# One transfer of 2 MB for each expert's down matrix, in place of two of 1 MB

## The chip, the core and the metric

The kernel runs on one core of a Trainium2 chip. The metric is device time in microseconds (us) from the start of the program to its end, as a median over runs. Engines are called by the profile's names: PE is TensorE (PEld its weight loads), DVE is VectorE, ACT is ScalarE, POOL is GpSimd, and SP is SyncE, which here issues nearly all transfers. The DMA engines are 16.

## The reference

The program is two blocks over 512 tokens of width 1024: a first block of two layers (hybrid mixers and a gated feed-forward), and a second block of two layers, each with mixers and a mixture of experts. The change touches the mixture of experts alone. Each token goes to 2 of 32 experts; an expert has a gate and an up matrix of 1024 x 512 and a down matrix of 512 x 1024, all float32, so 2 MB each:

```python
# for each token and each of its two experts e, with gate weight g
hidden = silu(x @ moe_w_gate[e]) * (x @ moe_w_up[e])     # 512 features
y     += g * (hidden @ moe_w_down[e])                    # 1024 features
```

## The kernel before

The expert phase (`expert_phase`, L2703 on) runs once in each layer of the second block. It walks over *spans*. A span is one load of an expert's three matrices with one or two *halves* of 64 token rows that use them: most spans have one half, five are wide and have two. `walk` (L2632) does the first spans one after another, then a loop of a fixed number of turns with two spans each, of which only as many are entered as the routing needs (the others are passed over), and then the last two spans outside of the loop.

The weights come in pieces of 1 MB, 8 KB in each of 128 partitions (`Weights.SLOT`, 2048 floats). An expert has six places: `UP_SLOTS` = 4 for the two halves of gate and up (first 512 input features, then the others), and `DOWN_SLOTS` = 2 for the two halves of the down matrix. There are two sets of places, for even and odd spans (`parity`); some of the up places lie in the older buffer `w_raw`, all down places in `expert_w_late`. Each place has its own semaphore in `loaded`. Inside a piece, partition p holds `k` consecutive rows of the matrix: `"o (p k) n -> p (o k n)"` with k = 2 for a down half (`KDN` = 2, rows of 4 KB) and 4 for a gate or up half (`KU` = 4, rows of 2 KB). Which hidden features lie in which partition follows from this, so the tokens' features must be turned in the same order: `features` (L2697) gives the columns for a turn, with a step of `tiles`.

The order of the work is written out by hand, in `step(n)` on each engine, and the two orders match:

- SP, in step n, loads the first gate and up halves of span n when TensorE has used those of span n-2 (`first_used`), then the second halves (`up_done`), then both down halves of span n-1 when the down products of span n-3 are done (`down_done`). In the loop and after it, it then stores finished rows. All of these go through one queue.
- TensorE, in step n, does the first half of the up products of span n (L2876), turns the hidden rows of span n-1 (L2885), does the second half of the up products, turns the token rows of the next span (L2852), and does the down products of span n-1 (L2902).

The down products wait for their halves one at a time, each in front of the products that read it:

```python
for r in range(DOWN):
    if h.n == s.halves[0].n:
        pe.wait_ge(loaded[weights.place(s.parity, UP + r)], s.loads())
    for k in range(KDN):
        kk = KDN * r + k
        for c in range(2): ...
```

ACT applies silu and copies the turned hidden rows, DVE multiplies with the up part and scales the results, and POOL gathers token rows and, for the first spans, scatters results.

Of the kernel before, what the change touches and what calls it, by code (L numbers as in the profile page):

```python
# [14 lines left out]
P = 128  # L15
# [142 lines left out]
class Weights:  # L158
# [17 lines left out]
    def load(self, eng, upto=None):  # L176

        while self.issued < min(upto or len(self.loads), len(self.loads)):
            s = self.issued
            if s >= self.RING:  # L180
                eng.wait_ge(self.split, s - self.RING + 1)
            raw = self.G["w_raw"][:, s % self.RING, :]
            for col, n, step, src in self.loads[s]:
                at = col % step
                to = raw[:, col - at:col - at + n * step].rearrange("p (k n) -> p k n", k=n)
                eng.dma_start(to[:, :, at:at + src.shape[2]], src).then_inc(self.loaded[s % self.RING], 16)
            self.issued += 1
# [1459 lines left out]
D_EXP = 512  # L1647
TOP_E = 2
HALF = P // 2
# [982 lines left out]
def walk(eng, further, step):  # L2632


    for n in range(FIXED):
        step(n)
    more = further()
    with eng.Fori(0, FURTHER) as j:
        with eng.If(more > j):
            for odd in range(2):  # L2640
                step(FIXED + odd, j)
    for odd in range(2):
        step(FIXED + odd, more, last=(odd == 1))
    step(FIXED + 2, more, end=True)
    return more


UP_SLOTS, DOWN_SLOTS = 4, 2
PLACES = UP_SLOTS + DOWN_SLOTS
EARLY = Weights.RING  # L2650
KU = KD // 2
KDN = D_EXP // P // DOWN_SLOTS


class ExpertWeights:
# [31 lines left out]

    def load(self, sp, r, parity, e):

        name, part = (("moe_w_gate_2", 0), ("moe_w_up_2", 0), ("moe_w_gate_2", 1), ("moe_w_up_2", 1), ("moe_w_down_2", 0), ("moe_w_down_2", 1))[r]  # L2690
        tiles = KU if r < UP_SLOTS else KDN
        k0 = part * tiles * P
        sp.dma_start(self.room(parity, r),
                     self.d[name][self.i, bass.ds(e, 1), k0:k0 + tiles * P, :].rearrange("o (p k) n -> p (o k n)", p=P)
                     ).then_inc(self.loaded[self.place(parity, r)], 16)
# [7 lines left out]
def expert_phase(nc, i, G, weights, router):  # L2703
# [5 lines left out]
    with Phase(nc, f"expert{i}") as ph:  # L2709
# [5 lines left out]
        hid = ph.sb("hidden", [HALF, 2, D_EXP])  # L2715
# [23 lines left out]
        ps, ident, d = G["ps"], G["ident"], G["d"]  # L2739
# [7 lines left out]
        def further(eng):  # L2747

            def read():
                eng.wait_ge(chain.table_set, 1)  # L2750
                return eng.value_load(G["block_table"][0:1, TABLE - 1:TABLE], min_val=0, max_val=FURTHER)
            return read
# [90 lines left out]
        @block.tensor  # L2843
        def _(pe):
            def rows_ready(h):
                pe.wait_ge(rows_loaded[h.parity], h.turns(16, 2))
                if h.n >= 2:
                    pe.wait_ge(x_copied, h.at(-1))

            def turn_rows(h):  # L2850
                for k in range(KD):
                    last = nc.tensor.transpose(rows_bank(h)[:, k * HALF:(k + 1) * HALF],  # L2852
                                               weights.features(xg[h.parity], k, KU), ident[0:HALF, 0:HALF])
                last.then_inc(rows_turned, 1)

            def hidden_ready(h):
                pe.wait_ge(hidden_done, h.at(1))
                if h.n >= 2:
                    pe.wait_ge(hidden_copied, h.at(-1))

            def up_part(s, part, ready, following):
                for w in range(2):
                    pe.wait_ge(loaded[weights.place(s.parity, 2 * part + w)], s.loads())
                for h in s.halves:
                    if part == 0:
                        pe.wait_ge(x_copied, h.at(1))
                        if h.n >= 2:
                            pe.wait_ge(hidden_done, h.at(-1))
                    for k in range(KU):
                        kk = KU * part + k  # L2870
                        for w in range(2):
                            if (h, k, w) == (s.halves[-1], KU - 1, 1):
                                for f in following:
                                    ready(f)
                            out = up_bank(h)[HALF * (1 - w):HALF * (2 - w), :]
                            last = nc.tensor.matmul(out, xT[:, h.parity, kk, :], weights.view(s.parity, 2 * part + w)[:, k, :],  # L2876
                                                    start=(kk == 0), stop=(kk == KD - 1))
                    if part == 1:
                        last.then_inc(up_done, 1)
                if part == 0:  # L2880
                    last.then_inc(first_used, 1)

            def turn_hidden(h):
                for k in range(D_EXP // P):
                    last = nc.tensor.transpose(hidden_bank(h)[:, k * HALF:(k + 1) * HALF],  # L2885
                                               weights.features(hid[:, h.parity, :], k, KDN), ident[0:HALF, 0:HALF])
                last.then_inc(hidden_turned, 1)

            def down(s, h, following):
                pe.wait_ge(hidden_copied, h.at(1))  # L2890
                if h.n >= 2:
                    pe.wait_ge(y_done, h.at(-1) * 2)
                for r in range(DOWN):
                    if h.n == s.halves[0].n:
                        pe.wait_ge(loaded[weights.place(s.parity, UP + r)], s.loads())
                    for k in range(KDN):
                        kk = KDN * r + k
                        for c in range(2):
                            if (kk, c) == (D_EXP // P - 1, 1):
                                for f in following:  # L2900
                                    hidden_ready(f)
                            last = nc.tensor.matmul(down_bank(h)[HALF * c:HALF * (c + 1), :], hT[:, h.parity, kk, :],  # L2902
                                                    weights.view(s.parity, UP + r)[:, k, c * BANK:(c + 1) * BANK],
                                                    start=(kk == 0), stop=(kk == D_EXP // P - 1))
                last.then_inc(down_done, 1)

            def step(n, j=None, last=False, end=False):
                this, before = Span(n, j), Span(n - 1, j)
                earlier = before.halves if n >= 1 else []
                following = [] if last or end else Span(n + 1, j).halves  # L2910
                if not end:
                    up_part(this, 0, hidden_ready, earlier)
                for h in earlier:
                    turn_hidden(h)
                if not end:
                    up_part(this, 1, rows_ready, following[:1])
                for h in following[:1]:
                    turn_rows(h)
                for h in earlier:
                    down(before, h, this.halves if last else [])  # L2920
                for h in following[1:]:
                    rows_ready(h)
                    turn_rows(h)

            chain.on_tensor(pe)
            rows_ready(Span(0).halves[0])
            turn_rows(Span(0).halves[0])
            walk(pe, further(pe), step)
# [1359 lines left out]
```

## Time and profile before

| what | value |
|---|---|
| median of 3 runs | 3058.25 us |
| lowest and highest run | 3056.32 and 3062.69 us |
| the profiled execution's own time | 3062.78 us |
| its span (first to last instruction) | 3060.9 us |
| mean granted TensorE clock | 0.952 of full speed |
| PE busy | 2758.2 us, 90% of the span |
| DVE busy | 1666.9 us, 54% |
| DMA | 654.79 MB, mean 214 GB/s |

The page's slices cut the span into 40 equal parts of 76.5 us; a digit is the busy share of a slice in tenths. In the rows of windows, each line is one stretch of the span: its length, the busy time and the instruction count of each engine, the granted TensorE clock, the mean busy share of the 16 DMA engines, and the rate. The share counts a packet's whole time in the stretch where it began, so it can come out a little above 1. "Landing" is when a transfer's semaphore is complete, counted from its issue. In a timeline row, the bracket at the end is the idle time of the engine before it and what ended it; "issue" means that the profile shows nothing that it waited for.

### The profile page before, as it was taken

The numbers are of one execution on the slowest core, as the hardware profiler recorded it, in microseconds if no ns is written. First come the engines' busy times: TensorE is split into PE (matmuls) and PEld (weight loads), VectorE is DVE, ScalarE is ACT, GpSimd is POOL, SyncE is SP. The second block draws the span as 40 slices with busy tenths as digits, with TensorE's granted clock in tenths as the row PEclk, the third lists the DMA queues.
The fourth block names the chain that finished last, engine by engine and source line by source line (L and its number), as shares of the span: only waits on it lengthen the run. The fifth ranks groups of instructions, "written<-read, shape, count | busy, mean of one in ns | idle before, by whom it ended". The sixth has DMA issues, their size and how long they took to land. (4 is left out here: it accounts for less than half of the span.)

```text
span 3060.9 us, 35761 instructions
## 1 busy us (share of the span) xinstructions
PE 2758.2 (90%) x13310; PEld 1836.7 (60%) x13310; DVE 1666.9 (54%) x2357; ACT 678.1 (22%) x1198; POOL 459.2 (15%) x307
## 2 busy tenths in 40 slices
PE   9988999999988999977996999985898986999984
PEld 7777788877777888854774434332675673333331
DVE  5576898565575998565886222113478753221113
ACT  1243211021233111046232000002335520000001
POOL 0120112311100113300000111101234101111101
PEclk9998999999989999988997999997999997999997
DMA  5132665324232664336226999998322328999997
GB/s 192 56 138 69 219 224 177 110 69 160 91 114 90 220 220 152 110 118 175 70 76 239 390 409 407 407 405 308 113 69 79 118 95 350 402 403 406 406 420 278
DMA packets 243567, 654.79 MB, mean 214 GB/s; under 512 B 26015, under 2 KB 142731, under 8 KB 190668
## 3 DMA queue, kind: packets, MB, share of 16 engines
q1 hardware_dynamic: 231820, 629.44, 55.5%
q0 software_dynamic: 11584, 23.16, 2.3%
q8 instruction: 104, 1.70, 0.2%
q14 instruction: 59, 0.48, 0.0%
HBM read 615.71 MB, written 52.48 MB: 218 GB/s over the span
## 5 line engine op out<-in xcount | busy, mean ns | idle before, releaser
L2876 PE MATMUL bank<-expert_w_late,expert_x_turned 128*64 128x512 f32 x1552 | 365.3, 616 | 32.7 <-DMA expert_w_late<-in_moe_w_up_dram 28.9
L153 PE MATMUL bank<-first_XH,first_w_high 128*128 128x512 f32 (+1 forms) x944 | 370.2, 392 | 0.1
L154 PE MATMUL bank<-first_XL,first_w_high 128*128 128x512 f32 (+1 forms) x944 | 363.4, 385 | 0.0
L155 PE MATMUL bank<-first_XH,first_w_low 128*128 128x512 f32 (+1 forms) x944 | 363.2, 385 | 0.0
L2968 DVE TENSOR_TENSOR expert_hidden<-expert_silu,bank 64x512 f32<-64x512 f32 x68 | 46.2, 679 | 500.5 <-ACT expert_silu L2944 500.4
L233 DVE TENSOR_TENSOR first_w_low<-w_raw,first_w_high 128x2048 fp32r<-128x2048 f32 (+2 forms) x94 | 287.1, 3054 | 3.2
L2876 PEld LDWEIGHTS bank<-expert_w_late,expert_x_turned 128*64 128x64 f32 x1552 | 113.9, 141 | 233.7 <-issue 230.8
L2902 PE MATMUL bank<-expert_w_late,expert_hidden_turned 128*64 128x512 f32 x1088 | 246.2, 597 | 1.3 <-ACT expert_hidden_turned L2938 1.3
L2982 DVE TENSOR_TENSOR expert_y<-bank,expert_y_gain 64x512 f32<-64x512 f32 x136 | 93.6, 688 | 234.3 <-PE bank L2902 157.2
L153 PEld LDWEIGHTS bank<-first_XH,first_w_high 128*128 128x128 f32 x944 | 179.7, 190 | 44.4 <-issue 9.8
L154 PEld LDWEIGHTS bank<-first_XL,first_w_high 128*128 128x128 f32 x944 | 179.9, 191 | 36.9 <-issue 2.9
L155 PEld LDWEIGHTS bank<-first_XH,first_w_low 128*128 128x128 f32 x944 | 179.5, 190 | 34.9
L231 DVE CAST first_w_high<-w_raw 128x2048 fp32r<-128x2048 f32 (+2 forms) x94 | 111.6, 1188 | 162.1 <-PE bank L155 136.8
L2876 PE MATMUL bank<-w_raw,expert_x_turned 128*64 128x512 f32 x624 | 148.6, 626 | 22.1 <-issue 15.1
L2814 POOL DMA_INDIRECT expert_x_rows<-h_rows,slot_token x68 | 67.5, 993 | 668.4 <-PE bank L2852 613.6
L2938 ACT COPY expert_hidden_turned<-bank 128x256 f32<-128x256 f32 x68 | 25.3, 372 | 587.0 <-PE bank L2885 585.9
L2902 PEld LDWEIGHTS bank<-expert_w_late,expert_hidden_turned 128*64 128x64 f32 x1088 | 73.7, 136 | 128.0 <-issue 122.8
L1577 POOL TENSOR_TENSOR ffn_hidden<-ffn_gate,ffn_conv 128x512 f32<-128x512 f32 x44 | 92.3, 2098 | 378.9 <-DVE ffn_conv L1511 378.9
L1472 ACT ACTIVATE ffn_conv<-bank,ffn_taps 128x512 f32<-128x512 f32 x88 | 68.5, 780 | 362.0 <-PE bank L155 361.9
L153 PE MATMUL bank<-first_w_high,ffn_hidden_high 128*128 128x512 f32 x352 | 139.6, 397 | 1.6 <-DVE first_w_low L233 1.6
L153 PE MATMUL bank<-first_w_high,first_XH 128*128 128x512 f32 x320 | 131.5, 411 | 10.5 <-PEq L119 9.7
L154 PE MATMUL bank<-first_w_low,ffn_hidden_high 128*128 128x512 f32 x352 | 139.2, 395 | 0.0
(563 smaller groups left out, 4888.0 us busy)
## 6 DMA issues: line engine op xcount, KB each, us to landing
expert_w_late<-in_moe_w_down_dram SPq DMA_DIRECT2D x116, 1024.0 KB, 21.6
expert_w_late<-in_moe_w_gate_dram SPq DMA_DIRECT2D x87, 1024.0 KB, 21.2
expert_w_late<-in_moe_w_up_dram SPq DMA_DIRECT2D x87, 1024.0 KB, 23.6
ffn_mod_w<-in_ada_w_dram SPq DMA_DIRECT2D x48, 1024.0 KB, 4.9
w_raw<-in_w_up_dram SPq DMA_DIRECT2D x88, 512.0 KB, 6.6
w_raw<-in_moe_w_gate_dram SPq DMA_DIRECT2D x29, 1024.0 KB, 17.9
w_raw<-in_moe_w_up_dram SPq DMA_DIRECT2D x29, 1024.0 KB, 20.1
w_raw<-in_w_down_dram SPq DMA_DIRECT2D x22, 1024.0 KB, 4.8
```

The lines of the kernel that those rows point to most:

```text
L153: nc.tensor.matmul(out, rounded(st[0]), rounded(mv[0]), start=start, stop=False)
L154: nc.tensor.matmul(out, rounded(st[0]), rounded(mv[1]), start=False, stop=False)
L155: return nc.tensor.matmul(out, rounded(st[1]), rounded(mv[0]), start=False, stop=stop)
L231: self.nc.vector.tensor_copy(rounded(high), raw).then_inc(self.high, 1)
L233: self.nc.vector.tensor_tensor(rounded(low), raw, high, ALU.subtract).then_inc(self.split, 1)
L1472: nc.scalar.activation(conv[:, i % 6, :], ps[i % BANKS][:, :], ACT.Identity, bias=taps[:, 3, ch:ch + 1], scale=taps[:, 2, ch:ch + 1]).then ...
L1577: nc.gpsimd.tensor_tensor(H[:, j, :], gate[:, j % 2, :], conv[:, (2 * j + 1) % 6, :], ALU.mult).then_inc(glu_done, 1)
L2814: pool.indirect_dma_start(xg[h.parity][:, :], None, G["h_dram"][:, :], bass.IndirectOffsetOnAxis(ap=G["slot_token"][0:HALF, h.row:h.row + ...
L2876: last = nc.tensor.matmul(out, xT[:, h.parity, kk, :], weights.view(s.parity, 2 * part + w)[:, k, :], start=(kk == 0), stop=(kk == KD - 1))
L2902: last = nc.tensor.matmul(down_bank(h)[HALF * c:HALF * (c + 1), :], hT[:, h.parity, kk, :], weights.view(s.parity, UP + r)[:, k, c * BANK: ...
L2968: nc.vector.tensor_tensor(hid[:, h.parity, :], sg[:, h.parity, :], up_bank(h)[0:HALF, :], ALU.mult).then_inc(hidden_done, 1)
L2982: nc.vector.tensor_tensor(y[:, h.parity, c * BANK:(c + 1) * BANK], down_bank(h)[at, :], gain[at, :], ALU.mult).then_inc(y_done, 1)
```

## The change

The two down halves of an expert are loaded by one transfer of 2 MB, 16 KB in each partition, into the two neighbouring places; its semaphore is that of the first place. Partition p then holds four consecutive rows of the down matrix (4p to 4p+3), and not two from each half, so the turn of the hidden rows takes its columns with a step of four. TensorE waits for the one semaphore in front of the first down product. `load` is still called for both places; the call for the second does nothing.

```diff
     def load(self, sp, r, parity, e):
 
+        if r >= UP_SLOTS:
+            n = self.place(parity, UP_SLOTS) - EARLY
+            if r == UP_SLOTS:
+                sp.dma_start(self.late[:, n:n + DOWN_SLOTS, :].rearrange("p s n -> p (s n)"),
+                             self.d["moe_w_down_2"][self.i, bass.ds(e, 1), :, :].rearrange("o (p k) n -> p (o k n)", p=P)
+                             ).then_inc(self.loaded[n + EARLY], 16)
+            return
...
             def turn_hidden(h):
                 for k in range(D_EXP // P):
                     last = nc.tensor.transpose(hidden_bank(h)[:, k * HALF:(k + 1) * HALF],
-                                               weights.features(hid[:, h.parity, :], k, KDN), ident[0:HALF, 0:HALF])
+                                               weights.features(hid[:, h.parity, :], k, D_EXP // P), ident[0:HALF, 0:HALF])
...
                 for r in range(DOWN):
-                    if h.n == s.halves[0].n:
+                    if h.n == s.halves[0].n and r == 0:
                         pe.wait_ge(loaded[weights.place(s.parity, UP + r)], s.loads())
```

On SP, the loads of one step of the expert phase before: two for gate and up, two more, and the two of the down matrix, each group behind its wait (the names in brackets are those under which the semaphores were first used).

```order
L2693 ISA [waits ffn0_high_done]
L2693 DMA expert_w_late<-in_moe_w_gate_dram 128x2048
L2693 DMA expert_w_late<-in_moe_w_up_dram 128x2048
L2693 ISA [waits bias_norm_mod_loaded0]
L2693 DMA expert_w_late<-in_moe_w_down_dram 128x2048
L2693 ISA
L2693 DMA expert_w_late<-in_moe_w_down_dram 128x2048
```

The same place on SP with the change:

```order
L2700 ISA [waits ffn0_high_done]
L2700 DMA expert_w_late<-in_moe_w_gate_dram 128x2048
L2700 DMA expert_w_late<-in_moe_w_up_dram 128x2048
L2693 ISA [waits bias_norm_mod_loaded0]
L2693 DMA expert_w_late<-in_moe_w_down_dram 128x4096
```

One transfer of 128 x 4096 stands where two of 128 x 2048 stood, behind the same wait; the loads ahead of it are the same.

On TensorE, the down products of a narrow span before, behind the turn of the next token rows; the second wait is for the second half of the matrix:

```order
L2852 MATMUL bank<-ident,expert_x_rows 128x64 x8
L2902 MATMUL bank<-expert_w_late,expert_hidden_turned 64x512 [waits project0_w_used,bias_norm_mod_loaded1,mix_out0_low_done]
L2902 MATMUL bank<-expert_w_late,expert_hidden_turned 64x512 x3
L2902 MATMUL bank<-expert_w_late,expert_hidden_turned 64x512 [waits project0_w_done]
```

The same place on TensorE with the change:

```order
L2859 MATMUL bank<-ident,expert_x_rows 128x64 x8
L2909 MATMUL bank<-expert_w_late,expert_hidden_turned 64x512 [waits project0_w_used,bias_norm_mod_loaded1,mix_out0_low_done]
L2909 MATMUL bank<-expert_w_late,expert_hidden_turned 64x512 x7
```

The wait in the middle is gone, and the eight products follow one wait, which stands where the first one stood. No instruction changes its place against the others.

## Rows read from the trace of the kernel before

**Rows 1.** The page's slices of the whole span, TensorE and DMA.

```profile
PE   9988999999988999977996999985898986999984
...
DMA  5132665324232664336226999998322328999997
```

**Rows 2.** Windows in phase one: PE, PEld, DVE, ACT, POOL, clock, DMA share, GB/s.

```profile
1700.00:1740.00 40.00, 40.00 (x198) 15.92 (x196) 8.65 (x13) 3.87 (x8) 3.78 (x5) 1.00 1.00 389
...
1860.00:1900.00 40.00, 39.38 (x193) 15.90 (x194) 9.34 (x14) 2.65 (x6) 7.66 (x9) 1.00 1.02 406
2020.00:2060.00 40.00, 33.14 (x148) 12.92 (x149) 7.97 (x12) 2.23 (x5) 2.83 (x3) 0.94 1.01 404
```

**Rows 3.** Windows in the second expert phase.

```profile
2680.00:2720.00 40.00, 40.00 (x198) 15.92 (x196) 8.36 (x13) 3.12 (x6) 7.53 (x8) 1.00 1.02 401
...
2920.00:2960.00 40.00, 35.09 (x164) 13.73 (x163) 6.59 (x10) 2.90 (x6) 2.83 (x3) 0.96 1.01 424
```

**Rows 4.** Waits from 1640 to 2150 us: total, times, longest.

```profile
PE bank L2876 <- DMA expert_w_late<-in_moe_w_up_dram: 11.7, 7, 2.7
...
PE bank L2902 <- ACT expert_hidden_turned L2938: 0.7, 1, 0.7
```

**Rows 5.** Waits from 2570 us to the end.

```profile
PE bank L2876 <- DMA expert_w_late<-in_moe_w_up_dram: 17.2, 10, 2.8
```

**Rows 6.** The page's DMA issues: size of each, median us to landing.

```profile
expert_w_late<-in_moe_w_down_dram SPq DMA_DIRECT2D x116, 1024.0 KB, 21.6
```

**Rows 7.** DMA packets from 1825 to 1843 us; then packets, MB, share of the SP queue.

```profile
DMA packets 1173, 7.59 MB, mean 421 GB/s; under 512 B 247, under 2 KB 247, under 8 KB 249
...
q1 hardware_dynamic: 1036, 7.56, 100.5%
```

**Rows 8.** DMA queue from 701 to 708 us, a load of constants.

```profile
q1 hardware_dynamic: 97, 3.03, 100.3%
```

**Rows 9.** DMA queue from 2155.5 to 2158.5 us, a load of modulation rows.

```profile
q1 hardware_dynamic: 79, 1.29, 103.2%
```

**Rows 10.** DMA queue from 2154 to 2159.5 us, the same load.

```profile
q1 hardware_dynamic: 136, 2.05, 94.3%
```

**Rows 11.** Tile expert_w_late, window 2041.9 to 2042.0: the one transfer in it.

```profile
L2693 SPq DMA_DIRECT2D expert_w_late<-in_moe_w_down_dram x1: 1657/1657/1657, 2041.7 to 2041.7; - x1
...
DMA to landing us min/median/max: 26.9/26.9/26.9
```

**Rows 12.** Timeline of TensorE at the end of phase one: start, length.

```profile
2068.60 3.65 PE L2902 MATMUL bank<-expert_w_late,expert_hidden_turned 128*64 128x512 f32 x16
2079.00 5.23 PE L2876 MATMUL bank<-w_raw,expert_x_turned 128*64 128x512 f32 x16 [6.75 <-issue]
...
2105.46 3.65 PE L2902 MATMUL bank<-expert_w_late,expert_hidden_turned 128*64 128x512 f32 x16 [0.65 <-ACT expert_hidden_turned L2938]
```

**Rows 13.** Tile expert_w_late, window 2093.9 to 2094.0: the last down transfer.

```profile
L2693 SPq DMA_DIRECT2D expert_w_late<-in_moe_w_down_dram x1: 336/336/336, 2093.8 to 2093.8; - x1
...
DMA to landing us min/median/max: 11.8/11.8/11.8
```

**Rows 14.** Timeline of TensorE at the end of phase two.

```profile
2986.99 3.65 PE L2902 MATMUL bank<-expert_w_late,expert_hidden_turned 128*64 128x512 f32 x16
2996.79 5.42 PE L2876 MATMUL bank<-w_raw,expert_x_turned 128*64 128x512 f32 x16 [6.15 <-issue]
...
3023.44 3.65 PE L2902 MATMUL bank<-expert_w_late,expert_hidden_turned 128*64 128x512 f32 x16 [0.65 <-ACT expert_hidden_turned L2938]
```

**Rows 15.** Lines L2885 and L2852, turns: duration ns min/median/max, first and last start.

```profile
L2885 PEld LDWEIGHTS bank<-ident,expert_hidden x272: 191/213/220, 1683.6 to 3022.4; 64*128 64x128 f32 x136
...
L2852 PEld LDWEIGHTS bank<-ident,expert_x_rows x544: 192/216/224, 1666.8 to 3007.2; 64*128 64x128 f32 x182
```

**Rows 16.** Tile expert_w_late over the whole span: all its transfers.

```profile
DMA to landing us min/median/max: 4.8/21.9/29.2
```

## The prediction

> **What bounds the kernel now.** I read the page's slices first, then windows inside the two expert phases, then the waits, then single transfers. The change touches only the expert phases, which are the two stretches in which the page's DMA digits stand at 9 without a break, about 1680 to 2105 us and about 2570 to 3020 us of the span [rows 1]. The windows say what limits them. In the first part of each phase TensorE is busy for 40.00 of 40 us while the DMA engines are full as well (share 1.00 to 1.02); in the second part TensorE drops to 33 to 35 us of 40 and the DMA share stays at 1.01 [rows 2, 3]. So the stream of weights never pauses, TensorE begins ahead of it and loses its lead, and from then on the stream sets the pace. The waits agree: TensorE waits 11.7 us in phase one and 17.2 us in phase two for up matrices, the last transfer of a pair that a product needs, and the down products on L2902 have no entry for a transfer at all; their one wait is 0.7 us for ScalarE [rows 4, 5]. A down transfer lands 21.6 us (median) after it is issued [rows 6], while 1 MB at the stream's 421 GB/s [rows 7] takes 2.5 us: more than eight transfers stand in the queue.
>
> Two prices follow. The time of a phase is the bytes ahead of a point, divided by the rate of the stream, and a cheaper transfer pays in full as long as the queue doesn't run dry. And whatever TensorE loses by waiting matters only where it reaches the end of the phase, or keeps a buffer so long that the queue runs dry.
>
> **The change part by part.** *Packets.* A down matrix is 2 MB. It went as two transfers of 128 rows of 8 KB, and goes as one of 128 rows of 16 KB; the bytes and their place in the stream stay. What can change is the time per byte. In a stretch of pure weight traffic the SP queue moved 1036 packets, 7.56 MB, at 100.5% of 16 engines' 18 us [rows 7]. That is 16 x 18 x 1.005 = 289.4 us of engine time for 7.56 MB / 8192 = 923 packets with data (the rest are small ones at the end of transfers): 313.5 ns each, ends included. Where the same queue loaded rows of 31 KB, 97 packets and 3.03 MB took 100.3% of 7 us [rows 8]: 16 x 7 x 1.003 / 97 = 1158 ns for 3.03 MB / 97 = 31,237 bytes. A straight line through both points is 13 ns and 0.0366 ns a byte, so 614 ns for 16 KB, against 627 ns for two of 8 KB. Each engine moves 8 such packets per matrix: 8 x 13 = 0.106 us saved. That is one end. The other is the only stretch with 16 KB packets, the load of one modulation row into all partitions: 79 packets at 103.2% of 3 us, 16 x 3 x 1.032 / 79 = 627 ns [rows 9], so no saving at all. The larger window around it is worse, 94.3% of 5.5 us for 2.05 MB or 125 packets, 664 ns each [rows 10]; that would be a loss of 8 x (664 - 627) = 0.30 us a matrix. I take 0.07 us, nearer to the line: the change reads 128 different rows, as the 31 KB load does, and not one row 128 times.
>
> *How many of them count.* There are 116 half transfers [rows 6], so 58 matrices, 29 a phase. In each phase two are loaded before the products start, and three land after TensorE has begun the last turn of its loop, from where its own chain of products runs to the end (below). That leaves 24 a phase: 48 x 0.07 = **3.4 us saved**.
>
> *The wait.* TensorE needed the first half of a matrix for its first eight products and the second half for the others, 3.65 / 2 = 1.8 us later; now it needs both at the start. In phase one's last loop turn, the second half was issued at 2041.7 us and landed 26.9 us later, at 2068.6 [rows 11], and the products started at 2068.60 [rows 12]. The last matrix was issued at 2093.8 and landed 11.8 us later, at 2105.6 [rows 13], and its products started at 2105.46 [rows 12]. So the second half is there within some 0.2 us of the time at which it will be needed. Phase two runs the same way, products at 2986.99 and 3023.44 [rows 14]. I count 0.1 us at each of the four: **0.4 us lost**. Elsewhere a late down product costs nothing, since TensorE waits for the next up matrix behind it (2.7 us the longest of 7) [rows 4]. Nor does the buffer go back too late: with 21.6 us of queue [rows 6] a delay of 0.2 us in an issue is covered a hundred times. If that cover were gone, the stream would stop for as long as TensorE waits.
>
> *SP and the rest.* SP issues 58 transfers fewer. SP waits for buffers for most of a phase, and its backlog is 21.6 us, so this is worth nothing; its stores of finished rows keep their place in the queue. The turned hidden rows are now read with a step of four elements and not two. The turns of token rows on L2852 already use four: their weight loads take 216 ns (median), those on L2885 213 ns [rows 15]. Four turns a half at 3 ns is nothing. The gap of 6.75 and 6.15 us before the last two experts, where TensorE passes over the unused turns of its loop [rows 12, 14], stays.
>
> The sum is -3.4 + 0.4 = -3.0 us. The profiled execution took 3062.78 us (span 3060.9), so 3059.8 for it; the median of the three runs stands 4.5 us below that execution, at 3058.25, which gives **3055.2 us**. What a measurement of this kernel can tell from no change is about 0.2%, 6.1 us, so the saving would be read as no difference.
>
> **A rule that says otherwise.** In this trace a 1 MB weight load needs 4.8 us to land when nothing is ahead of it [rows 16], and 2.5 us in the full stream [rows 7]. The Trainium skill, "DMA: Bandwidth & Descriptors", section on the anatomy of one DMA, gives each transfer a fixed cost of some 2 us beside its bytes, and advises fewer, larger transfers; its own fit was made on another issuing path. The trace agrees for a lone transfer (4.8 - 2.5 = 2.3 us), and not for a queued one, where that part lies beneath the next transfer. It makes the first rival.
>
> **The rivals.** *The fixed cost is paid per transfer even in the stream.* Then 48 transfers fewer save 48 x 2.3 = 110 us: 2948. Against it: at a DMA share of 1.00 to 1.02 [rows 2, 3] there are no 2.3 us holes between transfers to be saved. Chance 0.03.
>
> *Packets of 16 KB run slower than pairs of 8 KB* (slower than before). The place is the full stream, the price the 664 ns of the larger window [rows 10]: 48 x (0.30) = +14.2 us and the 0.4 of the waits, 3072.9. It decides from about 643 ns a packet, since 48 x 8 x 16 ns is the 6.1 us that can be measured. For it: this is the only stretch with packets of that size. Against it: the rows of 31 KB are faster per byte [rows 8], and a window inside the same load gives 627 [rows 9], so the excess sits at its edges. Chance 0.08.
>
> *The wait for the whole matrix reaches the end.* If TensorE came to its down products when only the first half was there, each of the four places named above would cost a full half, 2.5 us: +10 - 3.4 = +6.6, 3064.8. It needs TensorE over 2 us earlier against the stream than it is now [rows 11 to 14]. Chance 0.04.
>
> *Nothing changes.* The engines may cut a row of 16 KB into the pieces they used before, or the saving may be lost in a phase that TensorE bounds for longer than I read: 3058.3. Against the first: packets of 31 KB stand whole in the trace [rows 8]. Chance 0.21.
>
> **How the numbers follow.** The forecast has 0.64. Of it I give 0.15 to being read as faster: at the full 0.106 us it saves 5.1 us, and the runs of one kernel differ by 6.4 us (3056.32 to 3062.69). With the first rival that makes faster 0.18. Slower is the packet rival's 0.08 and 0.03 of the wait's 0.04: 0.11. The rest, 0.71, is no difference. The range goes from 5.1 us saved and 4 us of difference between runs (3049) to nothing saved, 0.4 us lost and a run 4.4 us above it (3063). It leaves out the packet rival at full price, the fixed cost, and most of the whole-half wait, 0.15 in all.
>
> **What would show it.** In the changed profile: 58 issues of 2048 KB; 16 KB packets at 605 to 627 ns in the stream; the same DMA share of 1.00 to 1.02; waits of the down products for a transfer appearing, of a few tenths of a us each at the two ends of each phase; the up waits in the second part about as before; both phases shorter by 1 to 2 us. Packets over 640 ns, a DMA share below 0.99 in the stream, or down waits of 2 us at the ends of the phases would make it wrong.

## The result and the profile after

| kernel | median us | lowest to highest | runs |
|---|---|---|---|
| before | 3060.47 | 3054.93 to 3063.42 | 20 |
| with the change | 3064.24 | 3058.45 to 3069.85 | 20 |

The ratio is 1.0014, 95% interval 1.0009 to 1.002. The kernel became slower by 2.8 to 6.1 us. The forecast was 3.0 us faster, 3055.2 us, and its range ended at 3063. (Over these twenty runs before itself stands 2.2 us above the 3058.25 of the three that the forecast began from.) The profiled execution of the changed kernel is one of the quickest of its twenty (3059.03 us), so its span can't be set against that of before; its parts can, with the clock kept in mind (last section).

The down transfers, as the page of the changed kernel lists them among the DMA issues (size of each, median us to landing):

```profile
expert_w_late<-in_moe_w_down_dram SPq DMA_DIRECT2D x58, 2048.0 KB, 24.0
```

There are 58 transfers of 2 MB where [rows 6] had 116 of 1 MB. Next, windows of the changed kernel at the same places of the phases as [rows 2, 3] (length, PE, PEld, DVE, ACT, POOL, clock, DMA share, GB/s):

```profile
1696.00:1736.00 40.00, 40.00 (x198) 15.93 (x196) 8.64 (x13) 3.87 (x8) 3.79 (x5) 1.00 1.00 389
1856.00:1896.00 40.00, 39.66 (x196) 16.10 (x197) 9.33 (x14) 2.69 (x6) 7.87 (x9) 1.00 1.01 404
2016.00:2056.00 40.00, 33.79 (x151) 13.29 (x152) 7.96 (x12) 2.33 (x5) 2.82 (x3) 0.94 1.02 406
2675.00:2715.00 40.00, 40.00 (x198) 16.25 (x198) 7.96 (x12) 3.50 (x7) 7.42 (x8) 1.00 1.02 406
2915.00:2955.00 40.00, 35.57 (x166) 14.11 (x164) 6.59 (x10) 2.90 (x6) 2.82 (x3) 0.96 1.01 427
```

Line for line they are the windows of before: TensorE full first, later 34 to 36 us of 40, DMA share 1.00 to 1.02. To price the stream, long windows of it serve best. Packets, MB and share of the SP queue, first in the kernel before, from 1720 to 1960 us and from 2600 to 2940 us:

```profile
q1 hardware_dynamic: 12717, 92.63, 95.1%
...
q1 hardware_dynamic: 18107, 130.92, 95.3%
```

and in the changed kernel, from 1716 to 1956 us and from 2595 to 2935 us:

```profile
q1 hardware_dynamic: 10630, 92.52, 95.0%
...
q1 hardware_dynamic: 15095, 131.05, 95.1%
```

In the first window that is 16 x 240 x 0.951 / 92.63 = 39.4 us of engine time per MB before, and 16 x 240 x 0.950 / 92.52 = 39.4 after; in the second 39.6 and 39.5. Some 2000 and 3000 packets fewer, and the same bytes in the same time. So nothing was saved in the stream, and nothing was lost. The records of the single packets say the same: in these windows one of 16 KB takes 645 and 646 ns on average (median 614), and two of 8 KB before took 644 and 646 (median 2 x 311).

What did change is at the very start of the phases, where no term of the prediction stood. The waits of TensorE for the first token rows of phases one and two, before:

```profile
PE bank L2852 <- DMA expert_x_rows<-h_rows,slot_token: 11.0, 1, 11.0
...
PE bank L2852 <- DMA expert_x_rows<-h_rows,slot_token: 9.6, 1, 9.6
```

and after (lines stand 7 higher in the changed kernel, so L2852 is L2859, L2876 is L2883, L2902 is L2909):

```profile
PE bank L2859 <- DMA expert_x_rows<-h_rows,slot_token: 12.6, 1, 12.6
...
PE bank L2859 <- DMA expert_x_rows<-h_rows,slot_token: 11.1, 1, 11.1
```

The rows come from POOL's first gather of the phase. Its own rows, for tile expert_x_rows in windows that hold this one gather (POOL's time for it, its issue, its landing), before, in phase one and in phase two:

```profile
L2814 POOL DMA_INDIRECT expert_x_rows<-h_rows,slot_token x1: 2172/2172/2172, 1657.5 to 1657.5; - x1
...
DMA to landing us min/median/max: 9.3/9.3/9.3
...
L2814 POOL DMA_INDIRECT expert_x_rows<-h_rows,slot_token x1: 2178/2178/2178, 2542.7 to 2542.7; - x1
...
DMA to landing us min/median/max: 7.9/7.9/7.9
```

and after:

```profile
L2821 POOL DMA_INDIRECT expert_x_rows<-h_rows,slot_token x1: 2168/2168/2168, 1651.5 to 1651.5; - x1
...
DMA to landing us min/median/max: 10.9/10.9/10.9
...
L2821 POOL DMA_INDIRECT expert_x_rows<-h_rows,slot_token x1: 2172/2172/2172, 2536.1 to 2536.1; - x1
...
DMA to landing us min/median/max: 9.5/9.5/9.5
```

POOL takes the same 2.2 us; the landing is 1.6 us later in each phase. TensorE has nothing else to do until it lands, so its first product starts later by that: (12.6 - 11.0) + (11.1 - 9.6) = **3.1 us** in all. What is on the DMA engines meanwhile are the two down matrices that SP loads ahead of the phase: in the changed kernel they are issued at 1640.5 and 1641.0 us and land at 1657.2 and 1663.8 us, on either side of the gather's landing at 1662.4.

The waits that the prediction did speak of, in the changed kernel from 2570 us to the end:

```profile
PE bank L2883 <- DMA expert_w_late<-in_moe_w_up_dram: 15.4, 9, 2.9
...
PE bank L2909 <- DMA expert_w_late<-in_moe_w_down_dram: 0.6, 2, 0.5
```

The wait for the whole matrix shows as 0.6 us in phase two and not at all in phase one. The profile of a later run of the same kernel (after_again, below) has more of it: 1.2 us once in phase one, and 1.4 in phase two, of which 1.12 stand ahead of the very last group of down products:

```profile
3028.71 3.65 PE L2909 MATMUL bank<-expert_w_late,expert_hidden_turned 128*64 128x512 f32 x16 [1.12 <-DMA expert_w_late<-in_moe_w_down_dram]
```

### The profile page after: what moved, and what is told of

The parts are those of the page before. It is cut to its first block and busy times, and to the rows that moved or that the text cites. A ratio compares the mean times of both kernels' runs of the same rounds, so it can differ in the third digit from the quotient of the medians.

```text
span 3057.2 us, 35595 instructions
## 1 busy us (share of the span) xinstructions
PE 2752.4 (90%) x13310; PEld 1833.5 (60%) x13310; DVE 1666.1 (54%) x2357; ACT 678.1 (22%) x1198; POOL 459.5 (15%) x307
## 5 line engine op out<-in xcount | busy, mean ns | idle before, releaser
L2883 PE MATMUL bank<-expert_w_late,expert_x_turned 128*64 128x512 f32 x1552 | 365.9, 617 | 34.7 <-DMA expert_w_late<-in_moe_w_up_dram 27.7
L2883 PEld LDWEIGHTS bank<-expert_w_late,expert_x_turned 128*64 128x64 f32 x1552 | 114.4, 141 | 236.6 <-issue 233.6
L2909 PE MATMUL bank<-expert_w_late,expert_hidden_turned 128*64 128x512 f32 x1088 | 246.2, 597 | 2.6 <-ACT expert_hidden_turned L2945 1.3
L2883 PE MATMUL bank<-w_raw,expert_x_turned 128*64 128x512 f32 x624 | 147.9, 623 | 19.5 <-issue 13.0
L2909 PEld LDWEIGHTS bank<-expert_w_late,expert_hidden_turned 128*64 128x64 f32 x1088 | 74.6, 136 | 129.0 <-issue 123.6
## 6 DMA issues: line engine op xcount, KB each, us to landing
w_raw<-in_moe_w_gate_dram SPq DMA_DIRECT2D x29, 1024.0 KB, 17.7
```

## The experiments

Four theories were set against each other. **Gather**: the packets of the first gather share each DMA engine with the initial down transfers and wait for one bulk packet in each turn, so larger bulk packets delay it. **Packet**: 16 KB packets take longer per byte in the stream. **Wait**: the wait for the whole matrix costs. **Made up**: a later start is hidden by the full stream. "Initial" are the two matrices loaded ahead of each phase; their `e` is a Python number, that of all others a register. In the table, the second column adds TensorE's waits for the first rows of both phases, as in the rows above (20.6 us before), and gives the difference to before. The third, also from the profiled run of each kernel, is the time from the issue of a phase's first gather to the end of its last down product, both phases together, as the difference to before (936.1 us). The fourth counts the phase starts, of two, at which TensorE's granted clock fell back once (last section). The last two are from all runs: the ratio of the times, with its interval, and the change that this makes of 3061 us.

| run | first rows, both phases us (to before) | phases, first gather to last product, to before us | clock falls | time to before us | ratio (95% interval) |
|---|---|---|---|---|---|
| before | 20.6 | 0 | 0 | 0 | 1 |
| hold_8 | 11.0 (-9.6) | -4.7 | 0 | -10.1 | 0.9967 (0.9955 to 0.9979) |
| hold_16 | 11.1 (-9.5) | -3.2 | 0 | -6.7 | 0.9978 (0.9967 to 0.9989) |
| start_2 | 18.6 (-2.0) | -0.8 | 0 | -4.6 | 0.9985 (0.9977 to 0.9994) |
| start_4 | 19.9 (-0.7) | -1.2 | 0 | -1.8 | 0.9994 (0.9984 to 1.0003) |
| wait_only | 20.7 (+0.1) | +4.9 | 1 | +1.2 | 1.0004 (0.9996 to 1.0013) |
| start_8 | 20.7 (+0.1) | +4.7 | 2 | +1.8 | 1.0006 (0.9995 to 1.0017) |
| start_16 | 23.8 (+3.2) | +5.7 | 1 | +2.1 | 1.0007 (0.9997 to 1.0016) |
| after_again | 22.9 (+2.3) | +8.5 | 2 | +4.3 | 1.0014 (1.0005 to 1.0022) |
| the change | 23.7 (+3.1) | +5.0 | 1 | +4.3 | 1.0014 (1.0009 to 1.002) |
| start_32 | 40.8 (+20.2) | +22.7 | 0 | +24.2 | 1.0079 (1.0065 to 1.0092) |

The third column has to be read with the fourth: wait_only and start_8, whose first rows came as before, are 4.9 and 4.7 us longer in their phases, with one fall and two, where the profiled run of before has none. A fall goes with some 2.8 us in phase one and 2.0 in phase two (an estimate, worked out in the last section). Less these, start_8 stands at -0.1, wait_only at 2.1, the change at 3.0, and start_16 and after_again at 3.7 us.

### Which matrices carry the cost: wait_only, start_8, start_16, after_again

All down loads in `load` go through one piece of code, with the number of transfers per matrix for the initial ones and for the others: 2 and 2 (wait_only), 2 and 1 (start_8), 1 and 2 (start_16). after_again is the change itself.

```diff
-            if r == UP_SLOTS:
-                sp.dma_start(self.late[:, n:n + DOWN_SLOTS, :]...)
+            pieces, half = 2 if isinstance(e, int) else 1, r - UP_SLOTS
+            rows = self.d["moe_w_down_2"][self.i, bass.ds(e, 1), :, :].rearrange("o (p h k) n -> p h (o k n)", p=P, h=pieces)
+            for h in range(pieces):
+                if (h > 0) == (half > 0):
+                    sp.dma_start(room[:, h * size:(h + 1) * size], rows[:, h, :]).then_inc(...)
```

TensorE waits for every piece ahead of the first down product. Expected of wait_only:

> Every down matrix again as two transfers of 1 MB with 8 KB packets; the new layout in the buffer and the wait for the whole matrix stay. Gather theory (the first gather of token rows of a phase shares the DMA engines with the initial down loads, and each of its packets waits behind one bulk packet, so bulk packets of 16 KB hold it up longer than those of 8 KB): the first gather lands 9.3 and 7.9 us after its issue as before, not 10.9 and 9.5; time within 0.5 us of before, 3 us or more under the change. Wait theory (the wait for the whole matrix is what costs): the 3.8 us over before stay, and the gathers don't matter. Packet theory (16 KB packets take longer per byte in the stream, 0.08 us a matrix over 48): as before, with the gathers at 9.3 and 7.9 not part of the reason; it can't be told from the gather theory by this run alone.

Of start_8:

> The change, but the two down matrices loaded ahead of each phase go as two transfers of 1 MB each (8 KB packets); the other 54 go as one of 2 MB. Gather theory: first gathers land after about 9.3 and 7.9 us, the first up product comes 1.6 us sooner after the gather's issue than in the change in each phase (11.4 and 10.1 us), time 3.1 us under the change, so 0 to 1 us over before. Packet theory: 54 of 58 matrices still have 16 KB packets, so 3.5 of the 3.8 us stay. Wait theory: all 3.8 us stay.

Of start_16:

> The opposite: only the two down matrices loaded ahead of each phase go as one transfer of 2 MB (16 KB packets), the other 54 as two of 1 MB. Gather theory: first gathers land after about 10.9 and 9.5 us, first up product 13.1 and 11.6 us after the gather's issue, time 3 us over before, like the change. Packet theory: 4 of 58 matrices have 16 KB packets, so 0.3 us over before. Wait theory: 3.8 us over before.

Of after_again:

> The change once more, on the same chip as the three others, as their measure: all theories expect 3.8 us (2.8 to 6) over before, first gathers landing after 10.9 and 9.5 us. If the gathers land here as before, or the difference is gone, the gather theory loses its ground.

Measured: the waits for the first rows in start_8, where 54 of 58 matrices have 16 KB packets,

```profile
PE bank L2862 <- DMA expert_x_rows<-h_rows,slot_token: 11.0, 1, 11.0
...
PE bank L2862 <- DMA expert_x_rows<-h_rows,slot_token: 9.7, 1, 9.7
```

and in start_16, where only the four initial ones have them:

```profile
PE bank L2862 <- DMA expert_x_rows<-h_rows,slot_token: 12.6, 1, 12.6
...
PE bank L2862 <- DMA expert_x_rows<-h_rows,slot_token: 11.2, 1, 11.2
```

The landings were 9.3 and 8.0 us in start_8, 9.3 and 7.9 in wait_only, 10.9 and 9.6 in start_16, 10.2 and 9.3 in after_again. The delay goes with the packets of the initial matrices and not with those of the other 54; that part of the gather theory is shown. The times are weaker. after_again repeats the cost, and the other three stand below it, but the intervals of the first three reach across each other: start_16 and start_8 stand 0.3 us apart, where the gather theory had 2 to 3. And wait_only does not exclude a cost of the wait of up to 4 us. Its profile has 14 waits of down products for a transfer, 5.5 us in all, where before has none; many stand shortly before a wait for an up matrix, which would have held TensorE anyway, but not all, and after_again's 1.12 us, shown with the result, is one that nothing follows. These four runs show where the delay comes from, not what it costs. That needed a larger delay, and a smaller one.

### Smaller packets ahead of a phase: start_4 and start_2

start_4 puts 4 for the initial pieces in the edit above. start_2 loads two half widths of each initial matrix:

```diff
+            if isinstance(e, int):
+                room = self.late[:, n:n + DOWN_SLOTS, :]....rearrange("p (k h n) -> p h k n", k=D_EXP // P, h=2)
+                rows = self.d["moe_w_down_2"][self.i, e, :, :].rearrange("(p k) (h n) -> p h k n", p=P, h=2)
+                sp.dma_start(room[:, r - UP_SLOTS, :, :], rows[:, r - UP_SLOTS, :, :]).then_inc(...)
```

> The change, but each of the two down matrices loaded ahead of a phase goes as four transfers with packets of 4 KB; the other 54 as one of 2 MB. Gather theory (each packet of the first gather waits for about five bulk packets in turn, 1.6 us for a doubling of the bulk packet from 8 to 16 KB): the first gathers land 0.8 us sooner than with 8 KB, after about 8.5 and 7.1 us, the first up product about 10.7 and 9.3 us after the gather's issue; time 1.5 us under before, if the stream's 16 KB packets cost nothing and the clock rises as it did before. Theory of a fixed delay (the gather waits for bytes, or for the end of the transfers in flight, and not for packets): 9.3 and 7.9 us, as with 8 KB.

> The change, but the two initial down matrices of a phase go as two transfers of 1 MB with packets of 2 KB. With 4 KB the first gathers landed after 9.1 and 7.4 us, with 8 KB after 9.3 and 7.9, with 16 KB after 10.2 to 10.9 and 9.3 to 9.6. Gather theory as it was stated (a fixed number of bulk packets ahead of the gather's): 2 KB would still shorten it, to 8.5 and 6.8 us at most. Theory with a fixed part (some 5 us of the delay beside a bulk stream does not depend on its packets; only the rise from 8 to 16 KB does): 9.0 to 9.2 and 7.1 to 7.4 us, as with 4 KB. Time in both cases 1 to 3 us under before, unless small packets hold up the bulk itself so long that the first down products wait.

The gathers landed after 9.1 and 7.4 us with 4 KB, and after 8.5 and 6.8 us with 2 KB. The 4 KB run missed its numbers (8.5 and 7.1) and led to the theory with a fixed part; the 2 KB run refuted that one (9.0 to 9.2 and 7.1 to 7.4) and met the older one at its bound. The delay falls with the packet all the way, though not in a straight line. start_2 is 1.8 to 7.0 us under before with the new layout, the wait for the whole matrix and 54 transfers of 2 MB all in place. So these three parts of the change cost nothing that its earlier start (2.0 us) does not outweigh; that it gains 4.6 and not 2.0 lies within the interval.

### The cost magnified: start_32

```diff
+            if r == UP_SLOTS and isinstance(e, int):
+                sp.dma_start(self.late[64 * parity:64 * parity + 64, n0:n0 + 2 * DOWN_SLOTS, :]...,
+                             self.d["moe_w_down_2"][self.i, bass.ds(e, 1), :, :].rearrange("o (p k) n -> p (o k n)", p=64)
+                             ).then_inc(self.loaded[n + EARLY], 16)
```

> The change, but each of the two initial transfers of a phase, still 2 MB, writes 64 partitions of 32 KB instead of 128 of 16 KB (the down rows of the first two experts get into each other's places, so that these two experts compute with the wrong down matrix; amounts of work and bytes stay; both waits for router rows stand ahead of the first of the two, where they end at once). It doubles the suspected cost. Gather theory: the first gathers land about 3 us later than with 16 KB, after 13 to 14 and about 12.5 us; first up product 15 to 16 and 14.5 us after the gather's issue; time 5 to 6 us over the change, about 9 us over before. Theory of a delay that depends on bytes in flight and not on packets: gathers after 10.9 and 9.5 us, time as the change, 3.8 us over before. Theory that a later start is made up in the stream: the gathers later, the time as the change.

The first rows came 20.2 us later than before, and the time rose by 24.2 us (19.9 to 28.2). The waits:

```profile
PE bank L2864 <- DMA expert_x_rows<-h_rows,slot_token: 20.4, 1, 20.4
...
PE bank L2864 <- DMA expert_x_rows<-h_rows,slot_token: 20.4, 1, 20.4
```

Beside the change it is 17.1 us more of delay and 19.9 us more time. So the delay is not made up in the stream: it arrives at the end in full.

Why it isn't made up stands in SP's program: the first loads of the loop wait until TensorE has used the first halves (`first_used`). TensorE's first up products of phase one and SP's first load behind them, in the kernel before and in start_32:

```profile
1668.91 5.47 PE L2876 MATMUL bank<-w_raw,expert_x_turned 128*64 128x512 f32 x16 [0.88 <-DVE expert_x_turned L2960]
1674.57 0.35 SPq L2693 DMA_DIRECT2D w_raw<-in_moe_w_gate_dram  x1
...
1675.20 5.45 PE L2888 MATMUL bank<-w_raw,expert_x_turned 128*64 128x512 f32 x16 [0.87 <-DVE expert_x_turned L2974]
1680.85 0.36 SPq L2705 DMA_DIRECT2D w_raw<-in_moe_w_gate_dram  x1
```

The load comes 5.7 us after the first product in both. By then the queue is empty: in before the last initial transfer landed at 1669.3 us, and from 1669.5 to 1674.5 SP's queue moved nothing. A later gather thus moves the whole stream. It also answers a rival that start_32 brings in itself, that its slower initial loads hold up the loads behind them: the second landed at 1675.1 us, before SP issued the next.
 The size of the delay was missed (landings of 18.7 and 18.8 us, not 13 to 14 and 12.5), because on 64 partitions a packet of 32 KB took not twice, but four times as long as one of 16 KB: 2561 ns against 611, the medians of the packet records while the gather is in flight. That makes the turns visible to the eye. Windows of the DMA packets in phase one of this run, at 1665.2 to 1666.2, 1667.0 to 1667.8 and 1667.8 to 1668.8 us; q1 is SP's queue, q0 POOL's:

```profile
q1 hardware_dynamic: 13, 0.43, 207.7%
q0 software_dynamic: 13, 0.00, 1.5%
...
DMA packets 0, 0.00 MB, mean 0 GB/s; under 512 B 0, under 2 KB 0, under 8 KB 0
...
q1 hardware_dynamic: 14, 0.46, 224.2%
q0 software_dynamic: 14, 0.00, 1.6%
```

In a microsecond 13 bulk packets start and 13 of the gather, all of 4 bytes; then nothing starts at all while the bulk packets run; 2.6 us later the next 14 and 14, and so again at 1670.4. The equal numbers fit engines that take one packet of the one queue, then one of the other. The Trainium skill has this in "DMA: Bandwidth & Descriptors", section on queues, rings and completion order: an engine goes round the queues for which it has work, a packet at a time, where a packet is some 9 to 17 descriptors. The runs agree with the going round. What they show of a turn is one packet record of the trace, the piece of one partition; how many descriptors a record holds, no run here shows. The length of a turn is then the time of one bulk packet, and the gather's delay counts the turns: (10.9 - 9.3) us / (0.611 - 0.309) us a packet = 5.3 in phase one and (9.5 - 7.9) / 0.302 = 5.3 in phase two between 8 KB and 16 KB, (18.7 - 10.9) / (2.561 - 0.611) = 4.0 and (18.8 - 9.5) / 1.950 = 4.8 up to 32 KB. Below 8 KB the count does not hold: the medians are 309, 161 and 88 ns, and the steps come out at 1.4 and 3.4 turns from 8 to 4 KB, and at 8.2 in both phases from 4 to 2 KB.

### No bulk beside the gather: hold_8 and hold_16

One line in SP's program, ahead of the initial down loads, in the kernel before (hold_8) and in the changed one (hold_16):

```diff
+            sp.wait_ge(rows_loaded[0], 16)
             for r in range(UP, PLACES):
                 weights.load(sp, r, 0, first)
```

> The kernel before (8 KB packets everywhere), with SP waiting for the landing of the first gather of a phase ahead of the four initial down transfers, so that nothing of them shares the engines with it. Gather theory: the first gather lands after some 4 us, like the third (3.85 and 4.11 us in the kernel before), first up product some 5 us sooner after the gather's issue in each phase (about 6.2 us), time 7 to 10 us under before. Rival: the delay of the gathers is made up in the full stream later, so the first product comes 5 us sooner and the time does not change by more than 1 us. Second rival: the held down matrices come too late for the first down products and for the first up loads of the loop behind them on SP; then part of the 10 us comes back as a wait for weights in the first 30 us of a phase.

> The change (16 KB packets everywhere) with the same wait on SP ahead of the two initial down transfers. Gather theory: with nothing in flight beside the first gather, the packet size stops to matter: gathers land as in the run with 8 KB packets and the same wait, and the time is within 1 us of that run. Packet theory (16 KB packets take longer in the stream): 3.5 us over that run. Wait theory (the wait for the whole matrix costs): 3.8 us over that run.

The waits of hold_8 for the first rows of both phases, and its waits for up matrices from 1700 to 2115 us:

```profile
PE bank L2853 <- DMA expert_x_rows<-h_rows,slot_token: 5.8, 1, 5.8
...
PE bank L2853 <- DMA expert_x_rows<-h_rows,slot_token: 5.2, 1, 5.2
...
PE bank L2877 <- DMA expert_w_late<-in_moe_w_up_dram: 13.8, 8, 2.8
...
PE bank L2877 <- DMA w_raw<-in_moe_w_up_dram: 4.7, 2, 3.1
```

With nothing beside them the gathers land after 4.1 and 3.5 us (4.0 and 3.7 in hold_16), so the packet size stops to matter there, as expected. (It moves on: the third gather, which now meets the bulk, lands after 8.8 and 8.7 us in hold_8 and after 10.0 and 10.2 in hold_16; TensorE has no wait for it.) **hold_8 takes 3051.55 us (median of 6 runs), 6.4 to 13.8 us under before: it beats both kernels.** hold_16 takes 3054.18. The made-up rival falls for this side too; the second rival holds in part: in phase one TensorE waits 18.5 - 14.0 = 4.5 us longer for up matrices than before (11.7 there for `expert_w_late`, [rows 4], and 2.3 for `w_raw`), since the held 4 MB now stand in the stream; from the first product to the last, phase one of the profiled run is 444.3 us long, before 440.2. By the two profiled runs the phases thus keep only about half of the 9.6 us (4.7 in the table), and by the runs' times all of it. The two profiled runs lie 11.5 us apart, and the other 6.7 stand outside of the phases, ahead of the first gather and between phase one and the gather of phase two. The hold touches neither stretch, and among the eleven profiled runs they spread by 6.5 and 7.8 us. So the profiled phases give the line 4.7 us and the times give it 10.1 (6.4 to 13.8); which is nearer stays open.

hold_16 is 3.4 us above hold_8 by the ratios, with intervals of 3 to 4 us on each side; in the phases of the profiled runs it is 1.6. The gather theory had expected no more than 1, so its number was missed, and 3.4 is next to what the packet and the wait theory gave (3.5 and 3.8). By time alone neither is excluded. That the packets cost nothing rests on the stream's engine time per MB above; that the wait does not cost all of it rests on its profile, where the down products wait 0.7 and 1.0 us for transfers.

## Why the prediction was wrong

**"Packets, 3.4 us saved": failed, measured 0.** By its median a 16 KB packet does run a little quicker than two of 8 KB (614 ns against 2 x 311 in the stream, 611 against 2 x 309 while the first gathers fly, within the forecast 605 to 627). But by the mean it does not (645 and 646 ns against 644 and 646), and per MB the full stream needs the same engine time. The prediction's own sign, packets over 640 ns, would have misled: the pairs of before stood there too. The straight line through [rows 7, 8] took the 13 ns that it gave to each packet for a price; in this stream it is not one. The lower bound of the term, no saving, was the measured one.

**"In each phase two are loaded before the products start", and so left out of the sum: this is the step that failed.** It counted these two for what their own products see, and not for who else is on the DMA engines while they load. The chain into the phase runs through a small transfer, and [rows 1 to 3], which begin where the stream is full, don't show it. The reading beneath it, that the stream of weights never pauses, fails at the same place: it stands still at the start of each phase until TensorE has used the first halves (read above in phase one). The missing term was +3.1 us in the two traces, and by start_32 such a delay reaches the end in full; by hold_8 its removal gives back all by the times, and half by the profiled phases. Of the 4.3 us (2.8 to 6.1) it leaves 1.2, less than the interval. What these are is not shown: waits for the whole matrix (0.6 and 2.6 us in the two profiles) and falls of the clock are both in the record.

**"The wait, 0.4 us": right in kind, not in place, and of uncertain size.** The rows show 0.6 us in phase two and none in phase one, in the middle of the phase and not at its ends; after_again has 2.6 in all, one wait of them at an end. At the two ends the first profile lost nothing. TensorE in the changed kernel, answering to [rows 12, 14]:

```profile
2101.64 3.65 PE L2909 MATMUL bank<-expert_w_late,expert_hidden_turned 128*64 128x512 f32 x16 [0.65 <-ACT expert_hidden_turned L2945]
...
3019.69 3.65 PE L2909 MATMUL bank<-expert_w_late,expert_hidden_turned 128*64 128x512 f32 x16 [0.65 <-ACT expert_hidden_turned L2945]
```

Their matrices landed at 2101.28 and 3019.38 us, 0.4 and 0.3 us ahead of the products. That is little: in after_again the last one came late, and its 1.12 us stand in the place of these 0.65.

**SP's issues, the turns of the hidden rows:** nothing was seen of either, as forecast. A phase has 28 and 30 matrices, not 29 and 29; that changes no term.

**The rivals.** The fixed cost per transfer is out by 110 us: 58 issues fewer saved nothing in a full queue. Slower packets are out by the stream's rows. The whole-half wait gave 3064.8, next to the measured 3064.24, but by 2.5 us at each of four places; the two profiles show nothing at seven of the eight, and 1.12 us at the eighth. The nearness of the number is luck. "Nothing changes", at 3058.3, was the nearest to what the stream does. A rival for transfers that run *beside* the changed ones was missing.

## What to carry to other kernels

Before making transfers larger, list what else is in flight with each of them: a transfer that is free in a full stream can stand in the way of a small one on the critical path, and it does so by the time of its packet, four to five times over here between 8 and 32 KB. Where a small gather opens a phase, let bulk loads wait until it has landed if nothing needs them sooner; here that one line was worth 6.4 to 13.8 us by the times, where the change lost 2.8 to 6.1. And a saving per packet that is read from two stretches with different traffic is no price for a stream that is already full.

## What the runs showed of the hardware

Packets of 32 KB into 64 partitions ran at a quarter of the speed per packet, and half the speed per byte, of 16 KB into 128: 2561 ns and 611 ns.

The clock adds a chance of its own at each start of a phase. TensorE in the changed kernel in phase one and then in phase two (start, length):

```profile
1664.61 5.74 PE L2883 MATMUL bank<-w_raw,expert_x_turned 128*64 128x512 f32 x16 [0.88 <-DVE expert_x_turned L2967]
...
1675.97 3.65 PE L2883 MATMUL bank<-expert_w_late,expert_x_turned 128*64 128x512 f32 x16 [1.09 <-DVE expert_x_turned L2967]
...
2547.68 6.23 PE L2883 MATMUL bank<-w_raw,expert_x_turned 128*64 128x512 f32 x16 [0.87 <-DVE expert_x_turned L2967]
...
2559.53 5.35 PE L2883 MATMUL bank<-expert_w_late,expert_x_turned 128*64 128x512 f32 x16 [1.09 <-DVE expert_x_turned L2967]
```

The third group of sixteen products takes 3.65 us in one phase and 5.35 in the other, where the granted clock falls back:

```profile
2550.00:2560.00 10.00, 8.91 (x38) 3.53 (x36) 1.28 (x2) 0.59 (x1) 0.79 (x1) 0.84 0.52 192
2560.00:2570.00 10.00, 10.00 (x44) 4.14 (x40) 0.24 (x1) 0.97 (x2) 0.15 (x1) 0.84 1.00 382
```

The mean of 0.84 in the second window lies between the levels of 1.2 and 2.4 GHz (0.50 and 1.00). Ahead of it stood a start at the lower level (the first group took 6.23 us) and the idle 1.09 us in front of the third group. In phase one the same stood ahead (5.74 us and 1.09), and the clock did not fall there.

In the 22 phase starts of all the profiled kernels it fell 7 times. In those 7 the 49th up product began 17.7 to 18.1 us after the first, in the other 15 after 15.0 to 15.9. Without the runs with a hold, phase one took 442.5 to 444.9 us from its first up product to its last down product with a fall and 439.7 to 442.3 without, phase two 475.7 to 476.9 and 473.8 to 474.7. The means lie 2.8 and 2.0 us apart, which is the estimate used above. It fell in 4 of the 6 starts beside 16 KB initial packets, in 3 of the 10 beside packets of 2 to 8 KB, in neither of the two beside 32 KB, in none of the 4 with the hold, and in neither phase of the profiled run of before. Whether a later gather makes it more likely was not tried, and stays open; part of the change's cost may lie there.
